# Eight expert jobs written out instead of looped over, in a two-layer encoder on one core

## The chip, the core and the metric

The kernel runs on one core of a Trainium2 chip. The metric is device time in microseconds (us) from the first to the last instruction of the program with what lies around it, taken over several executions. The engines are TensorE (PE in the rows; PEld is its weight load), VectorE (DVE), ScalarE (ACT), GpSimd (POOL) and SyncE (SP). Each has its own instruction stream and its own sequencer, and they meet only at semaphores. In the rows a "q" behind an engine (PEldq, SPq) marks what its sequencer does alone: register work, branches, waits and the issue of DMAs.

## The reference, cut to what matters

Two pre-norm layers over 256 tokens of width 1024 in f32. Layer 0 ends in a dense SwiGLU, layer 1 in a mixture of eight experts, of which each token takes two:

```python
logits = t @ w_router
top_vals, top_idx = lax.top_k(logits, 2)
gates = sum(one_hot(top_idx) * softmax(top_vals)[..., None], axis=1)
for e in range(8):
    out += gates[:, e:e+1] * ((silu(t @ e_gate[e]) * (t @ e_up[e])) @ e_down[e])
```

An expert has three matrices of 1024 x 3584 or 3584 x 1024, 42 MiB together in f32, and all of them must come from HBM once. Which tokens go to which expert is known only when the router has run on the chip.

## The kernel before, in words

The engines' streams are written by hand, one `@block` function for each engine. Layer 0, the attention of layer 1 and the router are straight code but for a loop over the dense SwiGLU. Then comes the part that the change touches.

**Jobs.** The router writes a table `jobtab` (lines 1552 to 1566). A job is up to 128 tokens of one expert. Jobs 0 to 7 are the first jobs of experts 0 to 7; an expert with more than 128 tokens gets a second job, from number 8 on. The table holds each job's expert, a flag that tells whether it has more than 64 tokens ("wide"), and the number of jobs `njobs`, which is 9 with these inputs. Jobs 2, 3 and 6 are wide, the other six are not.

**What a job does.** TensorE gathers the job's tokens by a matmul with a selection matrix, then walks through the expert's weights in 42 granules of 1 MiB: gate and up projections in four strips, and behind each strip its part of the down projection; the result is scattered back into x. `large` (wide jobs) splits each weight into a high and a low part, ScalarE the first (`split_hi`, line 971), VectorE the second (`split_lo`, line 1275), and does three matmuls for each product. `small` feeds raw weights to TensorE and needs one matmul for each; two 64-column halves run side by side.

**Order and buffers.** SyncE issues all weight loads in the order of the granules (`job_loads`, line 411). The 42 granules of a job share 12 places in SBUF (`PLACE`, line 68), so a load waits at line 423 until TensorE has used the granule that lay there before (semaphore `w_used`), and it may run up to 12 granules ahead, into the next job. TensorE waits for a granule to land (`wait_landed`, line 757) in `small`, and for its low part (line 833) in `large`.

**The loops.** Each of the four engines has one loop over the jobs: SyncE at line 432, TensorE at 938, ScalarE at 1246, VectorE at 1671. Its counter `n` is in a register, so the level of every wait in the body is worked out in registers (`n * JOBG + ...`). On TensorE, ScalarE and VectorE the body reads the flag of its job from SBUF (`read_wide`, line 288) and branches, with the code of `large` first and that of `small` behind it:

```python
with pe.Fori(0, njobs) as n:
    wide = read_wide(pe, n)
    with pe.If(wide == 1):      # line 954
        large(n, ...)
    with pe.Else():
        small(n, ...)
```

So a narrow job branches over the code of `large`, a wide job branches at its end over the code of `small`, and every job ends in a branch back to line 938.

Of the kernel before, what the change touches and what calls it, by code (L numbers as in the profile page):

```python
# [39 lines left out]
FF, NE = 3584, 8  # L40
# [9 lines left out]
JOBG = 6 * JF  # L50
NEAR = 5
NSLOT = NEAR + RAW + 1
# [44 lines left out]
def build_trunk(nc, x, positions, norm_mix, w_in, q_norm, k_norm, sink, w_fmix, g_attn_out,  # L97
                g_fourier_out, w_out, norm_ffn, ffn_gate, ffn_up, ffn_down, w_router,
                e_gate, e_up, e_down, consts, out):
    with ExitStack() as ctx:  # L100
# [225 lines left out]
        def _(sp):  # L326
# [7 lines left out]
            def used(g):  # L334

                sp.wait_ge(w_used, g + 1)
# [56 lines left out]
            def weights(e):  # L393
                w = [w_[0].rearrange("e (k p) n -> e p k n", p=P)[bass.ds(e, 1)].rearrange("e p k n -> (e p) k n")
                     for w_ in (e_gate, e_up)]
                return w + [e_down[0].rearrange("e (g p k) n -> e p g k n", p=P, k=2)[bass.ds(e, 1)]
                            .rearrange("e p g k n -> (e p) g k n")]

            def job_src(w, i):
                wg, wu, wd = w  # L400
                for s in range(STRIPS):
                    if i in DN[s]:
                        return wd[:, 4 * s + DN[s].index(i)]
                    for q, at in enumerate(GU[s]):
                        if i in (at, at + 1):
                            v = wu if i == at else wg
                            if s < 3:
                                return v[:, 2 * q:2 * q + 2, 1024 * s:1024 * (s + 1)]
                            return v[:, 4 * q:4 * q + 4, 3072:FF]

            def job_loads(n, w, granules):
                for i in granules:
                    src = job_src(w, i)
                    if isinstance(n, int) and i < NSLOT:
                        if NEAR <= i < NEAR + RAW:
                            used(moe_base - RAW + i - NEAR)
                        elif i == NEAR - 1:
                            sp.wait_ge(h_s, 24)
                        elif i == 0:
                            sp.wait_ge(h_s, 20)  # L420
                    elif i != DN[0][0]:

                        used(n * JOBG + moe_base + max(map(before_in_slot, (i, i + 1) if i + 1 == DN[0][0] else (i,))))
                    load(job_slot(i), src, slot_landed[PLACE[i]])

            def expert_of(n):
                return sp.value_load(jobtab[0:1, bass.ds(n, 1)], min_val=0, max_val=NE - 1)

            first, rest = range(NSLOT), range(NSLOT, JOBG)
            job_loads(0, weights(0), first)  # L430
            njobs = read_jobs(sp)
            with sp.Fori(0, njobs - 1) as n:
                job_loads(n, weights(expert_of(n)), rest)
                job_loads(n + 1, weights(expert_of(n + 1)), first)
            job_loads(njobs - 1, weights(expert_of(njobs - 1)), rest)

            for t in range(TT):

                sp.wait_ge(xadd_s, njobs * 4 + 2 * t + 2)
# [62 lines left out]
        def _(pe):  # L502
# [278 lines left out]
            def small(n, *around):  # L781

                def gu(s, quarters):

                    for q in quarters:
                        w = [wait_landed(n, GU[s][q] + v) for v in range(2)]
                        ks = 2 if s < 3 else 4
                        for h in range(HALVES[s]):
                            for kk in range(ks):
                                k = ks * q + kk  # L790
                                at_ = kk * 512 * HALVES[s] + h * 512
                                for v in range(2):
                                    m = mm(bank[h][v * HALFP:(v + 1) * HALFP, :], xF[:, k, :], w[v][:, at_:at_ + 512],
                                           k == 0, k == KD - 1)
                            if k == KD - 1 and h < HALVES[s] - 1:
                                m.then_inc(fh_s, 1)
                        m.then_inc(w_used, 2)

                def act_ready(s):

                    pe.wait_ge(mo.act, n * CHUNKS + 2 * s + HALVES[s])

                def act_T(s):

                    act_ready(s)
                    for h in range(HALVES[s]):
                        for b in range(4):
                            m = nc.tensor.transpose(bank[2 + h][:, b * P:(b + 1) * P], down_rows(actg[:, h, :], b), ident)  # L808
                        m.then_inc(mo.T, 1)

                def down(s):

                    pe.wait_ge(mo.lo, n * CHUNKS + 2 * s + HALVES[s])
                    for d, i in enumerate(DN[s]):
                        w = wait_landed(n, i)
                        for c in range(2):
                            for kk in range(2):
                                m = mm(bank[4 + c][kk * HALFP:(kk + 1) * HALFP, :], actF[:, 2 * d + kk, :],
                                       w[:, (2 * kk + c) * 512:(2 * kk + c + 1) * 512], i == DN[0][0], i == JOBG - 1)
                        m.then_inc(w_used, 1)  # L820

                in_order(gu, down, act_T, act_ready, *around)
# [112 lines left out]
            mix(1)  # L935
            router()
            njobs = read_jobs(pe)
            with pe.Fori(0, njobs) as n:
                wide = read_wide(pe, n)

                def scatter_last():
                    pe.wait_ge(yc_s, n * 2 + 2)
                    pe.wait_ge(gst_s, n + 1)
                    scatter(selS, ysb, 4, sca_s)

                def gather_next(half):
                    if half == 0:
                        pe.wait_ge(sel_s, n + 2)
                    gather(half, selG, gth_s)

                def y_free():
                    pe.wait_ge(xadd_s, n * 4 + 4)

                with pe.If(wide == 1):
                    pe.wait_ge(xlo_s, n * 2 + 2)
                    large(n, scatter_last, gather_next, y_free)
                with pe.Else():
                    pe.wait_ge(xlo_s, n * 2 + 2)
                    small(n, scatter_last, gather_next, y_free)
            pe.wait_ge(yc_s, njobs * 2 + 2)  # L960
            pe.wait_ge(gst_s, njobs + 1)
            scatter(selS, ysb, 4, sca_s)
# [3 lines left out]
        def _(act):  # L966
# [276 lines left out]
            njobs = read_jobs(act)  # L1243
            act.wait_ge(yz_s, 2)
            nc.scalar.activation(warm, eps, ACT.Silu)
            with act.Fori(0, njobs) as n:
                wide = read_wide(act, n)

                def y_last():
                    act.wait_ge(w_used, n * JOBG + moe_base)  # L1250
                    y_copy()

                with act.If(wide == 1):
                    large(n, y_last)
                with act.Else():
                    small(n, y_last)
            act.wait_ge(w_used, njobs * JOBG + moe_base)
            y_copy()

# [2 lines left out]
        def _(dve):  # L1262
# [405 lines left out]
            njobs = read_jobs(dve)  # L1668
            start_steps = steps[0]
            STEPS = 3  # L1670
            with dve.Fori(0, njobs) as n:
                base_v[0] = n * STEPS
                wide = read_wide(dve, n)

                def scattered(t):

                    for c in range(2):
                        dve.wait_ge(sca_s, n * 4 + 2 * t + c + 1)
                        add_x(4 + 2 * t + c, t, c, xadd_s)

                def way_back(idx):

                    select_slots(selS, tmpS, idx, gst_s, link)

                def next_way_in():

                    nc.vector.tensor_scalar(sidx, sidx, float(P), None, ALU.add)
                    link(nc.vector.tensor_scalar(iota, iota, float(P), None, ALU.add))
                    select_tokens(selG, tmpS, iota, sel_s, link)

                with dve.If(wide == 1):
                    steps[0] = start_steps
                    large(n, scattered, lambda: way_back(sidx[:, 0:1]), next_way_in)
                    assert steps[0] == start_steps + STEPS
                with dve.Else():
                    steps[0] = start_steps
                    small(n, scattered, lambda: way_back(sidx[:, 1:2]), next_way_in)
                    assert steps[0] == start_steps + STEPS
            for t in range(TT):
                for c in range(2):  # L1700
                    dve.wait_ge(sca_s, njobs * 4 + 2 * t + c + 1)
                    add_x(4 + 2 * t + c, t, c, xadd_s)
# [55 lines left out]
```

## Time and profile before

| | us |
|---|---|
| median of the 3 runs shown | 1479.82 |
| the 3 runs | 1472.72, 1479.82, 1479.97 |
| the profiled execution, its own time | 1472.96 |
| its span in the trace | 1471.1 |
| first to last instruction of the job part, about | 466 to 1466 |

The busy shares of the page are 93% for PE, 44% for DVE and 36% for ACT, and the 16 DMA engines moved 466.6 MB, 317 GB/s over the whole span. These are means over stages with different limits, so the rows are read stage by stage. Job by job, from the matmuls of the timeline: job 0 from 473 us, job 1 from 563, job 2 (wide) from 676, job 3 (wide) from 804, job 4 from 932, job 5 from 1027, job 6 (wide) from 1134, job 7 from 1264, job 8 from 1359.

### The profile page before, as it was taken

Reading aid. Unit: us, or ns where it says so; the run is one execution under the profiler, and the core shown is the slowest. Engines: PE = TensorE matmul, PEld = TensorE weight load, DVE = VectorE, ACT = ScalarE, POOL = GpSimd, SP = SyncE. Lnnn points to the kernel's source line nnn. Section 1 sums busy time; section 2 is a strip of 40 time slices with the busy share of each in tenths; the row PEclk is TensorE's granted clock in tenths of the full one; section 3 lists DMA queues with packets and bytes.
Section 4 is the critical chain, followed back from the end, with each engine's and each line's share of the span. In section 5 each row is a group of like instructions: output and inputs, shape, how many; then the busy total and the mean of one; then the engine's idle time right before and its main releaser. Section 6 shows DMA issues by size and latency. Waiting matters only on the chain.

```text
span 1471.1 us, 16933 instructions
## 1 busy us (share of the span) xinstructions
PE 1360.9 (93%) x6252; PEld 877.8 (60%) x6253; DVE 645.1 (44%) x651; ACT 531.5 (36%) x584; POOL 11.5 (1%) x24
## 2 busy tenths in 40 slices
PE   7999999998987998888999999997988999997977
PEld 5777888887775333326788788533324888533323
DVE  5655445446554200106987888300202898300200
ACT  4644443434442000005677677100002677100000
POOL 0010000000000000000000000000000000000000
PEclk9999999999996999999999999999998999999999
DMA  9276555554035999999999779999999989999996
GB/s 338 99 113 219 196 175 196 190 180 157 1 116 230 363 408 412 413 411 410 375 385 411 304 294 410 388 411 409 413 409 412 412 319 410 390 412 408 413 410 267
DMA packets 125289, 466.60 MB, mean 317 GB/s; under 512 B 7447, under 2 KB 9623, under 8 KB 107192
## 3 DMA queue, kind: packets, MB, share of 16 engines
q1 hardware_dynamic: 124112, 462.63, 80.6%
q0 software_dynamic: 1120, 3.25, 1.6%
q8 instruction: 38, 0.62, 0.2%
q14 instruction: 11, 0.09, 0.0%
q10 hardware_dynamic: 8, 0.00, 0.0%
HBM read 464.81 MB, written 1.05 MB: 317 GB/s over the span
## 4 chain that ended last, share of the span: by engine, by line
PE 72%; DMA 19%; DVE 3%; issue 2%; ACT 2%; SPq 2%; ACTq 0%; DVEq 0%
PE bank L504 69%; DMA raw<-in_e_down_dram 6%; DMA raw<-in_e_gate_dram 5%; DMA probsT<-in_e_up_dram 3%; DMA posT<-in_e_gate_dram 3%; DMA side<-in_e_gate_dram 2%; SPq L341 2%; DVE wlo L1273 1%; ACT whi L979 1%; PE bank L853 1%; PE bank L808 1%; PE bank L527 1%; PE bank L698 0%; ACT hT_hi L1017 0%; DVE hT_lo L1273 0%
## 5 line engine op out<-in xcount | busy, mean ns | idle before, releaser
L504 PE MATMUL bank<-whi,hT_hi 128*128 128x512 f32 (+1 forms) x1056 | 367.1, 396 | 18.7 <-DVE hT_lo L1273 6.9
L1273 DVE TENSOR_TENSOR wlo<-raw,whi 128x2048 fp32r<-128x2048 f32 (+1 forms) x124 | 281.4, 2274 | 122.6 <-ACT whi L979 122.1
L504 PE MATMUL bank<-raw,zs 128*64 128x512 f32 x1008 | 285.9, 604 | 15.6 <-DMA raw<-in_e_gate_dram 7.8
L979 ACT ACTIVATE whi<-raw 128x2048 fp32r<-128x2048 f32 x122 | 233.3, 1917 | 134.3 <-PE bank L504 134.3
L504 PE MATMUL bank<-wlo,hT_hi 128*128 128x512 f32 (+1 forms) x720 | 280.2, 389 | 0.0
L1273 DVE TENSOR_TENSOR probs<-bank,zs 64x512 f32<-64x512 f32 x42 | 27.7, 683 | 512.4 <-PE bank L504 392.2
L504 PEld LDWEIGHTS bank<-whi,hT_hi 128*128 128x128 f32 x1056 | 204.0, 193 | 65.6 <-issue 14.5
L504 PE MATMUL bank<-whi,actT 128*128 128x512 f32 x560 | 176.9, 392 | 0.9 <-DVE actT L1273 0.9
L504 PEld LDWEIGHTS bank<-raw,zs 128*64 128x64 f32 x1008 | 86.8, 138 | 137.7 <-issue 108.2
L504 PE MATMUL bank<-side,zs 128*64 128x512 f32 (+1 forms) x416 | 154.1, 593 | 12.3 <-DMA raw<-in_e_gate_dram 5.7
L504 PEld LDWEIGHTS bank<-wlo,hT_hi 128*128 128x128 f32 x720 | 138.6, 192 | 27.0 <-issue 0.7
L504 PE MATMUL bank<-whi,hT_lo 128*128 128x512 f32 (+1 forms) x384 | 147.0, 383 | 0.0
L1184 ACT ACTIVATE zs<-bank 64x512 f32<-64x512 f32 x42 | 25.0, 594 | 319.4 <-PE bank L504 319.4
L504 PEld LDWEIGHTS bank<-whi,actT 128*128 128x128 f32 x560 | 105.2, 188 | 23.9 <-issue 1.1
L1021 ACT ACTIVATE zs<-bank 128x256 f32<-128x256 f32 (+1 forms) x75 | 30.6, 425 | 231.6 <-PE bank L808 187.3
L504 PE MATMUL bank<-wlo,actT 128*128 128x512 f32 x280 | 109.9, 392 | 0.0
L504 PE MATMUL bank<-posT,zs 128*64 128x512 f32 x144 | 77.9, 692 | 14.0 <-DMA side<-in_e_gate_dram 14.0
L504 PE MATMUL bank<-cst,zs 128*64 128x512 f32 (+1 forms) x176 | 79.1, 594 | 8.6 <-DMA raw<-in_e_gate_dram 4.4
L504 PEld LDWEIGHTS bank<-side,zs 128*64 128x64 f32 (+1 forms) x416 | 50.2, 154 | 61.3 <-issue 59.4
L504 PEld LDWEIGHTS bank<-whi,hT_lo 128*128 128x128 f32 x384 | 72.7, 189 | 14.2
L504 PE MATMUL bank<-probsT,zs 128*64 128x512 f32 x144 | 60.8, 642 | 15.1 <-issue 7.9
L504 PE MATMUL bank<-hT_raw,zs 128*64 128x512 f32 x192 | 66.4, 597 | 2.3 <-DMA raw<-in_e_gate_dram 1.5
(167 smaller groups left out, 1108.7 us busy)
## 6 DMA issues: line engine op xcount, KB each, us to landing
raw<-in_e_down_dram SPq DMA_DIRECT2D x90, 1024.0 KB, 13.7
raw<-in_e_gate_dram SPq DMA_DIRECT2D x63, 1024.0 KB, 13.9
side<-in_e_gate_dram SPq DMA_DIRECT2D x36, 1024.0 KB, 14.0
raw<-in_e_up_dram SPq DMA_DIRECT2D x36, 1024.0 KB, 18.1
cst<-in_e_up_dram SPq DMA_DIRECT2D x27, 1024.0 KB, 12.9
side<-in_e_up_dram SPq DMA_DIRECT2D x27, 1024.0 KB, 16.8
probsT<-in_e_up_dram SPq DMA_DIRECT2D x18, 1024.0 KB, 17.4
posT<-in_e_gate_dram SPq DMA_DIRECT2D x18, 1024.0 KB, 18.1
```

The costliest lines, as they stand in the source:

```text
L341: sp.dma_start(dst, src).then_inc(done, 16)
L504: return nc.tensor.matmul(o, a, b, start=start, stop=stop)
L527: m = nc.tensor.transpose(bank[i][:, k * P:(k + 1) * P], hs[:, t, at_:at_ + P], ident)
L808: m = nc.tensor.transpose(bank[2 + h][:, b * P:(b + 1) * P], down_rows(actg[:, h, :], b), ident)
L853: m = nc.tensor.transpose(bank[6 + h][:, b * P:(b + 1) * P], down_rows(actg[:, h, :], b), ident)
L979: nc.scalar.activation(whi[:, off % SPL, :], src, ACT.Copy).then_inc(hi_ready, count)
L1021: return nc.scalar.activation(o, i, ACT.Copy).then_inc(s, 1)
L1184: nc.scalar.activation(sgate[0:HALFP, h, :], bank[h][HALFP:P, :], ACT.Silu).then_inc(mo.silu, 1)
L1273: return nc.vector.tensor_tensor(o, a, b, op)
```

## The change

The loop over the first eight jobs is unrolled in the program text: `job(n)` is called with `n` a Python integer for 0 to 7, on TensorE, ScalarE and VectorE, and SyncE's loads are written out in the same way. All semaphore levels in them become constants. The flag is still read from the table and still branched on in each copy, so each copy has its own `large` and its own `small`. Jobs from number 8 on stay in a loop, behind a test. On SyncE job 0 loads expert 0 by a constant address throughout; for the other jobs the expert's number is still read from the table. The order of the loads and what each waits for stay as they were.

```diff
--- before.py
+++ after.py
@@ -411,7 +411,7 @@
             def job_loads(n, w, granules):
                 for i in granules:
                     src = job_src(w, i)
-                    if isinstance(n, int) and i < NSLOT:
+                    if isinstance(n, int) and n == 0 and i < NSLOT:
                         if NEAR <= i < NEAR + RAW:
                             used(moe_base - RAW + i - NEAR)
                         elif i == NEAR - 1:
@@ -429,11 +429,14 @@
             first, rest = range(NSLOT), range(NSLOT, JOBG)
             job_loads(0, weights(0), first)
             njobs = read_jobs(sp)
-            with sp.Fori(0, njobs - 1) as n:
-                job_loads(n, weights(expert_of(n)), rest)
-                job_loads(n + 1, weights(expert_of(n + 1)), first)
-            job_loads(njobs - 1, weights(expert_of(njobs - 1)), rest)
-
+            job_loads(0, weights(0), rest)
+            for n in range(1, NE):
+                job_loads(n, weights(expert_of(n)), range(JOBG))
+            with sp.If(njobs > NE):
+                with sp.Fori(NE, njobs) as n:
+                    w = weights(expert_of(n))
+                    job_loads(n, w, first)
+                    job_loads(n, w, rest)
             for t in range(TT):
 
                 sp.wait_ge(xadd_s, njobs * 4 + 2 * t + 2)
@@ -935,7 +938,9 @@
             mix(1)
             router()
             njobs = read_jobs(pe)
-            with pe.Fori(0, njobs) as n:
+
+            def job(n):
+
                 wide = read_wide(pe, n)
 
                 def scatter_last():
@@ -957,6 +962,11 @@
                 with pe.Else():
                     pe.wait_ge(xlo_s, n * 2 + 2)
                     small(n, scatter_last, gather_next, y_free)
+            for n in range(NE):
+                job(n)
+            with pe.If(njobs > NE):
+                with pe.Fori(NE, njobs) as n:
+                    job(n)
             pe.wait_ge(yc_s, njobs * 2 + 2)
             pe.wait_ge(gst_s, njobs + 1)
             scatter(selS, ysb, 4, sca_s)
@@ -1243,7 +1253,8 @@
             njobs = read_jobs(act)
             act.wait_ge(yz_s, 2)
             nc.scalar.activation(warm, eps, ACT.Silu)
-            with act.Fori(0, njobs) as n:
+            def job(n):
+
                 wide = read_wide(act, n)
 
                 def y_last():
@@ -1254,6 +1265,11 @@
                     large(n, y_last)
                 with act.Else():
                     small(n, y_last)
+            for n in range(NE):
+                job(n)
+            with act.If(njobs > NE):
+                with act.Fori(NE, njobs) as n:
+                    job(n)
             act.wait_ge(w_used, njobs * JOBG + moe_base)
             y_copy()
 
@@ -1668,7 +1684,9 @@
             njobs = read_jobs(dve)
             start_steps = steps[0]
             STEPS = 3
-            with dve.Fori(0, njobs) as n:
+
+            def job(n):
+
                 base_v[0] = n * STEPS
                 wide = read_wide(dve, n)
 
@@ -1696,6 +1714,11 @@
                     steps[0] = start_steps
                     small(n, scattered, lambda: way_back(sidx[:, 1:2]), next_way_in)
                     assert steps[0] == start_steps + STEPS
+            for n in range(NE):
+                job(n)
+            with dve.If(njobs > NE):
+                with dve.Fori(NE, njobs) as n:
+                    job(n)
             for t in range(TT):
                 for c in range(2):
                     dve.wait_ge(sca_s, njobs * 4 + 2 * t + c + 1)
```

## Rows read from the trace of the kernel before

**Rows 1.** Page, the span in 40 slices of 36.8 us.

```profile
PE   7999999998987998888999999997988999997977
DMA  9276555554035999999999779999999989999996
```

**Rows 2.** Busy time by stretch; PE, PEld, DVE, ACT, POOL, then PEclk, DMA share, GB/s.

```profile
804.00:932.00 128.00, 127.84 (x576) 104.83 (x576) 106.11 (x68) 85.27 (x59) 0.00 (x0) 1.00 0.89 346
954.00:1133.00 179.00, 155.12 (x714) 58.44 (x713) 16.07 (x28) 19.05 (x35) 0.00 (x0) 0.97 1.02 409
1133.00:1264.00 131.00, 130.19 (x572) 106.84 (x572) 106.94 (x69) 85.09 (x58) 0.00 (x0) 0.98 0.97 385
```

**Rows 3.** Waits of SyncE, 804 to 932, then 954 to 1133: total, times, longest.

```profile
SPq L341 <- PE bank L504: 103.7, 30, 10.5
...
SPq L341 <- PE bank L504: 56.6, 26, 5.7
```

**Rows 4.** DMA issues at 953.2 and at 1050.0: last number, us to landing.

```profile
raw<-in_e_down_dram SPq DMA_DIRECT2D x1, 1024.0 KB, 5.7
...
raw<-in_e_down_dram SPq DMA_DIRECT2D x1, 1024.0 KB, 16.8
```

**Rows 5.** Chain that ended last, around the start of job 5: start, us, what.

```profile
1023.29 3.71 issue
...
1050.60 18.66 DMA raw<-in_e_down_dram
```

**Rows 6.** Line 833's register work in job 2; PE's costliest group in job 3.

```profile
L833 PEldq ALU_OP  x20: 32/32/36, 739.5 to 834.2; - x20
...
L504 PE MATMUL bank<-whi,hT_hi 128*128 128x512 f32 x224 | 72.0, 397 | 0.2 <-DVE wlo L1273 0.2
```

**Rows 7.** TensorE's slow branches: duration ns min/median/max, start us.

```profile
L954 PEldq COMPARE_BRANCH  x1: 3487/3487/3487, 468.3 to 468.3; - x1
...
L938 PEldq COMPARE_BRANCH  x1: 6084/6084/6084, 1019.5 to 1019.5; - x1
...
L938 PEldq COMPARE_BRANCH  x1: 6041/6041/6041, 1351.8 to 1351.8; - x1
```

**Rows 8.** DMA queues: all of the span, 672 to 800, 803 to 927 (only queue).

```profile
q8 instruction: 38, 0.62, 0.2%
...
q8 instruction: 4, 0.07, 0.2%
...
q1 hardware_dynamic: 10282, 42.63, 88.1%
```

**Rows 9.** Busy time by short stretch, columns as in rows 2.

```profile
468.00:472.00 4.00, 2.11 (x8) 0.81 (x6) 0.00 (x0) 2.26 (x3) 0.00 (x0) 1.00 0.32 125
798.00:806.00 8.00, 8.00 (x40) 6.75 (x40) 5.78 (x4) 5.21 (x7) 0.00 (x0) 1.00 1.02 409
1020.00:1030.00 10.00, 6.02 (x24) 1.84 (x20) 0.00 (x0) 1.09 (x2) 0.00 (x0) 0.83 1.02 407
...
1360.00:1370.00 10.00, 10.00 (x38) 3.44 (x36) 0.00 (x0) 0.00 (x0) 0.00 (x0) 0.77 1.02 408
```

**Rows 10.** TensorE's branch at line 954, and the matmuls that start the next job.

```profile
L954 PEldq COMPARE_BRANCH  x2: 75/124/174, 800.1 to 801.5; - x2
...
804.21 0.39 PE L504 MATMUL bank<-whi,hT_hi 128*128 128x512 f32 x1
...
L954 PEldq COMPARE_BRANCH  x2: 172/190/207, 927.7 to 929.1; - x2
...
931.89 0.64 PE L504 MATMUL bank<-probsT,zs 128*64 128x512 f32 x1
```

**Rows 11.** TensorE's read of the flag, between jobs 2 and 3.

```profile
L288 PEldq TENSOR_LOAD <-jobtab x1: 298/298/298, 800.8 to 800.8; - x1
```

**Rows 12.** The same branch on ScalarE (1253) and VectorE (1691), all jobs.

```profile
L1253 ACTq COMPARE_BRANCH  x12: 37/42/54, 471.7 to 1349.4; - x12
...
L1691 DVEq COMPARE_BRANCH  x12: 47/53/66, 472.5 to 1341.5; - x12
```

## The prediction

> **What bounds the kernel now.** I read the page's slices first. From slice 13 on, where the jobs begin, DMA stands at 9 almost throughout, with dents in slices 19, 20, 22, 23, 28 and 32, and it is there that PE stands at 9 without a break [rows 1]. So two limits take turns, and the table by stretch separates them. From 954 to 1133, where jobs 4 and 5 run, the DMA engines are full (share 1.02, 409 GB/s) and PE has idle time; in job 3, from 804 to 932, PE is busy for 127.84 of 128 us and the DMA share is 0.89; job 6, 1133 to 1264, is like it [rows 2]. In job 3 SyncE spends 103.7 of the 128 us waiting for TensorE to give a place back; from 954 to 1133 it is 56.6 of 179 [rows 3]. The third view tells whether such a wait costs anything. A load issued at 953.2 lands after 5.7 us, so next to nothing was queued ahead of it and the DMA engines had run dry; one issued at 1050.0 lands after 16.8 us, behind some 11 us of queue [rows 4]. The loads at 833.1 and 1285.5 are like the first. So TensorE sets the end from the start of job 2 (676) to 953, early in job 4, and again from the start of job 6 (1134) to 1285, early in job 7. Elsewhere in the job part the HBM stream sets it, with a queue that hides some 10 us of delay on TensorE.
>
> The chain that ended last has to be read with this in mind. It runs through 3.71 us of "issue" at 1023.29, TensorE, and then a load of 18.66 us [rows 5]. That load sat mostly in the queue, so the chain's way through TensorE there is one of two, and the slower one is the stream.
>
> **The change part by part.**
>
> *Register work.* In a wide job the wait at line 833 takes a register operation of 32 ns, 20 of them in the stretch shown; in job 3 the costliest group of matmuls had 0.2 us of idle time ahead of it in all [rows 6]. TensorE's sequencer runs ahead of its matmuls, so taking these away gives 0, bounded by 20 x 32 ns = 0.6 us for each of three wide jobs, or 2 us. On ScalarE and VectorE the like lies beside PE, which is busy for 127.84 of 128 us [rows 2]; if that cover were gone, it would be their waits that one sees. On SyncE it lies in front of the queue of loads. I take 0 to -2 us, and -1.
>
> *Branches on TensorE.* This is the step that counts. Most branches there take 0.08 to 0.25 us, but three took 3.49, 6.08 and 6.04 us [rows 7, 10]. The first is job 0's branch over the code of `large`, to code that was not met before. The other two are the back edge after jobs 4 and 7, each the first narrow job behind a wide one. Queue q8 tells what they are: it moved 38 packets of 16 KB of instructions in the span, 4 of them in job 2, the first wide job, and in job 3, the second one, there is no such queue at all [rows 8]. Code that was just run is still there; code that was not is fetched by DMA, and a branch into it waits. While DMA was light (share 0.32) the wait was 3.49 us; at a share of 1.02 it was 6.08 [rows 7, 9].
>
> The Trainium skill, page "Runtime: NRT & Kernel Launch", section "Instruction fetch mechanics", says that instructions are prefetched in sequence in blocks of 16 KiB, that a taken branch out of what is held waits for a DMA, and that kernels prefer full unrolling for this reason. The packets of 16 KB and the three waits agree; what the advice would make of this change is rival 1.
>
> In the changed program every copy is new code. A narrow job branches once, over its own `large`; a wide job branches once at its end, over its own `small`; nothing is run twice, so none of the eight targets can be held from before. Two bodies in sequence (narrow, then wide) need no taken branch: jobs 1 to 2 and 5 to 6. Job 8 in the remaining loop branches over `large` too. That makes nine waits where there were three.
>
> Where they fall decides. Jobs 0, 1, 5 and 8 wait in stretches of the stream: job 0 as now, and at the start of job 5 the present 6.08 us left the DMA share at 1.02 [rows 9], so these cost 0. What hides them is the queue of 11 us. Three places are left, all in the stretches of TensorE, with DMA full (1.02 around 800 [rows 9]), so 6.06 us, the mean of two, for a single one:
>
> (a) Job 2 to 3. The sequencer reaches the branch at 800.1, and the first matmul of job 3 starts at 804.21: a lead of 4.1 us [rows 10]. Behind the branch come the flag's read (0.30 us [rows 11]), its check and the second branch, 0.8 us together by their starts of 800.8 and 801.5, and about 0.3 us to the first matmul. Loss: 6.06 + 1.1 - 4.1 = 3.1 us; with 3.49 for the wait, 0.5.
>
> (b) Job 3 to 4. Here are two: the end of job 3's `large`, and 0.8 us later job 4's branch over its own. The lead is 931.89 - 927.7 = 4.2 us [rows 10]. The first costs 6.06. During the second the loads run out, as SyncE waits for TensorE, so it lies between 3.49 and 6.06; I take 4.8, the middle, as neither row is nearer. Loss: 6.06 + 4.8 + 1.1 - 4.2 = 7.8 us; 3.9 with both at 3.49, 9.0 with both at 6.06.
>
> (c) Job 6 to 7: the same two, 7.8 us.
>
> *Clock.* Behind the present stall at 1019 the granted clock was 0.83 over 10 us, so 3.4 us at the lower level, 1.2 GHz, which loses 1.7 us of work [rows 9]. In ten us behind the one at 1352 it was 0.77, which loses 2.3 us. I take 1.7 for each of (a), (b) and (c), 5.1; bounds 0 and 7.
>
> *Other engines.* ScalarE and VectorE get the same branches. None of their 12 each took over 66 ns, the first visits among them [rows 12], so 0; were they to wait 6 us, they would do so while TensorE waits too, and a part would show. SyncE's code has no branch in the eight jobs, and its order is kept: 0. The instruction fetches themselves go through the same DMA engines; 38 packets are 0.62 MB, or 1.5 us at 410 GB/s, and some 15 more would be 0.6 us, within the rounding.
>
> Sum: 3.1 + 7.8 + 7.8 + 5.1 - 1 = 22.8, so **+23 us**. Bounds: all waits at 3.49 and no clock loss, 0.5 + 3.9 + 3.9 - 2 = +6; all at 6.06 with the larger clock loss, 3.1 + 9.0 + 9.0 + 7 = +28. On the profiled execution's own 1472.96 the sum gives 1496. The median of the runs shown lies 6.9 us above that execution (one run is beside it, two at 1479.8), which makes 1503 against the median. No row says at which of the two levels the changed kernel's median will fall; I forecast 1499, between them.
>
> **The rivals.**
>
> 1. *Faster: the back edges.* The two stalls at 1019.5 and 1351.8 go, as these jobs are followed by sequential code, and the constants trim the rest. For it speaks the chain, which runs through both as 3.7 and 3.6 us of "issue", and it is what the skill's advice to unroll promises. Priced by the chain it gives 7.3 + 2, so 1464 by the execution, 1470 by the median. It decides if the stream does run dry in these stalls, and if forward branches into new code cost little. Against it: the DMA share of 1.02 at just this place [rows 9], the queue of 11 us [rows 4], and job 0's forward branch, 3.49 us [rows 7]. Chance 0.08.
>
> 2. *No change: the new targets are held after all*, because what is fetched reaches further ahead than I think, as ScalarE and VectorE seem to show, where even first branches stay below 66 ns [rows 12]. Then nothing happens on the path: -2 to +3 us, 1471 to 1483. Against it: TensorE's code is much longer, 4 packets for a part of one wide job [rows 8], and 3.49 us were paid for this very jump. Chance 0.14.
>
> 3. *Slower by more:* ScalarE or VectorE wait as well at their new branches. Then a wide job's first high parts come late behind TensorE's own stall, and 5 to 10 us come on top: 1501 by the execution to 1513 by the median. Rows 12 speak against it. Chance 0.07.
>
> That the change does not do what it says comes under rival 2 as well: the flag is still branched on, so the copies keep the control flow that costs, and only its constants are gained.
>
> **How the numbers follow.** The forecast, stalls on TensorE's path, has 0.71; its own range is 1479 (+6 by the execution) to 1508 (+28 by the median). The range for 8 in 10 reaches over rival 3 and leaves out rival 1 and most of rival 2: 1480 to 1512. A measurement of this kernel can tell some 0.5%, or 7.4 us, from no change; the forecast's bounds of +6 to +28 lie almost all above that, and so does rival 3. Slower by over 0.5%: 0.71 + 0.07 = 0.78. Within: 0.14. Faster: 0.08.
>
> **What would show it.** Right: branches at lines 954 of 3 to 6 us on TensorE, one in each of jobs 0, 1, 4, 5, 7 and 8 and at the end of 2, 3 and 6; packets on q8 in every job, well over 38 in all; PE gaps of 2 to 4 us between jobs 2 and 3 and of 7 to 9 behind jobs 3 and 6, with the granted clock at half behind some; the dry loads near 953 and 1285 later by the sum so far; DMA share near 1.02 in jobs 1, 5 and 8 all the same. Wrong: branches below 0.3 us there, or stalls as priced while the loads near 953 keep their time, or a stream of jobs 4 and 5 that gets shorter than 179 us for the same loads.

## The result and the profile after

The changed kernel takes **1503.0 us** (median of 4 runs, 1500.4 to 1504.32); the kernel before, run beside it, takes 1476.27 (4 runs, 1472.51 to 1479.97). The ratio is 1.018, with a 95% interval of 1.0155 to 1.0206. The profiled execution has a time of its own of 1503.41 us and a span of 1501.6; it stands 30.45 us above the one that the prediction summed against.

The page of the changed kernel, its slices and two of its DMA queues, which answer to [rows 1, 8]:

```profile
PE   7999999998987989889999999798978999797987
...
DMA  9276555553037999999898699699999989799996
...
q8 instruction: 64, 1.05, 0.3%
q14 instruction: 31, 0.25, 0.0%
```

The reader sees PE and DMA fall together in slices 25 and 34 (counted from 0; PE to 7 in both, DMA to 6 and 7), around 940 and 1280 us, where all four digits of before are 9, and 64 packets of instructions on q8 where there were 38.

TensorE's branches at line 959 (line 954 before) by stretch, in order: the start of job 0, of job 1, the end of job 2 and start of 3, the end of job 3 and start of 4, the start of job 5, the end of job 6 and start of 7, the start of job 8. The columns are minimum, median and maximum in ns, then first and last start in us:

```profile
L959 PEldq COMPARE_BRANCH  x1: 3847/3847/3847, 469.1 to 469.1; - x1
...
L959 PEldq COMPARE_BRANCH  x1: 5986/5986/5986, 563.9 to 563.9; - x1
...
L959 PEldq COMPARE_BRANCH  x2: 81/3094/6108, 802.1 to 809.0; - x2
...
L959 PEldq COMPARE_BRANCH  x2: 5992/6417/6842, 934.4 to 941.2; - x2
...
L959 PEldq COMPARE_BRANCH  x1: 6058/6058/6058, 1038.7 to 1038.7; - x1
...
L959 PEldq COMPARE_BRANCH  x2: 6048/6392/6735, 1278.2 to 1285.0; - x2
...
L959 PEldq COMPARE_BRANCH  x1: 6092/6092/6092, 1383.1 to 1383.1; - x1
```

These are nine long branches where there were three [rows 7]. What they do to the matmuls is in TensorE's timeline; it lists the first matmul of jobs 3, 4 and 7 with the idle time before it in brackets:

```profile
809.23 0.48 PE L507 MATMUL bank<-whi,hT_hi 128*128 128x512 f32 x1 [2.85 <-issue]
...
948.18 1.09 PE L507 MATMUL bank<-probsT,zs 128*64 128x512 f32 x1 [9.47 <-issue]
...
1291.87 1.09 PE L507 MATMUL bank<-probsT,zs 128*64 128x512 f32 x1 [9.39 <-issue]
```

Before, jobs 3 and 4 began at 804.21 and 931.89 with no such gap [rows 10]. The busy times by stretch (columns as in rows 2) show where it is lost, and where not:

```profile
564.00:574.00 10.00, 6.78 (x26) 2.33 (x24) 0.00 (x0) 1.08 (x2) 0.00 (x0) 0.84 1.03 408
...
676.00:686.00 10.00, 8.86 (x33) 7.24 (x34) 7.78 (x5) 6.68 (x6) 0.00 (x0) 0.83 1.03 409
...
810.00:820.00 10.00, 10.00 (x39) 8.11 (x38) 5.24 (x3) 4.31 (x3) 0.00 (x0) 0.84 0.71 261
943.00:953.00 10.00, 4.82 (x12) 1.64 (x14) 0.00 (x0) 0.00 (x0) 0.00 (x0) 0.50 0.18 63
1038.00:1048.00 10.00, 6.76 (x26) 2.18 (x27) 0.00 (x0) 1.47 (x3) 0.00 (x0) 0.86 1.03 408
1288.00:1298.00 10.00, 6.13 (x16) 2.06 (x18) 0.00 (x0) 0.00 (x0) 0.00 (x0) 0.51 0.06 18
1383.00:1393.00 10.00, 6.14 (x24) 2.10 (x22) 0.00 (x0) 1.09 (x2) 0.00 (x0) 0.85 1.03 408
```

Behind the two large stalls the DMA share is 0.18 and 0.06: SyncE waits for places (its longest wait from 948 to 1148 is 15.1 us, where [rows 3] have 5.7), so the stream stops with TensorE. Behind the branches at the starts of jobs 1, 5 and 8, just as long for a single one, it is 1.03, and they cost nothing. The clock is at its lower level, 1.2 GHz, throughout the first row of a large stall (0.50), and TensorE was busy in it for 4.82 us, so 2.4 us of work are lost there; by the second row of that kind (0.51, 6.13 us busy) it is 3.0, and by the one behind job 3's start (0.84) 1.6. By the row at the start of job 2 (0.83, 8.86 us busy) it is another 1.5. The sum is 2.85 + 9.47 + 9.39 = 21.7 us of stalls, 7.0 of clock behind them and 1.5 at job 2: 30.2, against 30.45 measured between the two profiled executions.

The loads that run into an empty queue, early in jobs 4 and 7 [rows 4], are issued at 971.93 and 1316.14, where they were at 953.24 and 1285.54: 18.7 and 30.6 us later. The first of them in the list of DMA issues:

```profile
raw<-in_e_down_dram SPq DMA_DIRECT2D x1, 1024.0 KB, 4.9
```

### The profile page after: what moved, and what is told of

Same layout as the page of the kernel before. It is cut to its first block, busy times and chain, and to the rows that moved or that the text cites. A ratio compares the mean times of both kernels' runs of the same rounds, so it can differ in the third digit from the quotient of the medians.

```text
span 1501.6 us, 15830 instructions
## 1 busy us (share of the span) xinstructions
PE 1371.7 (91%) x6252; PEld 885.6 (59%) x6253; DVE 644.9 (43%) x651; ACT 532.1 (35%) x584; POOL 11.5 (1%) x24
## 4 chain that ended last, share of the span: by engine, by line
PE 70%; DMA 20%; DVE 4%; issue 2%; ACT 2%; SPq 2%; ACTq 0%; DVEq 0%
PE bank L507 67%; DMA raw<-in_e_down_dram 7%; DMA raw<-in_e_gate_dram 6%; DMA probsT<-in_e_up_dram 3%; DVE wlo L1289 2%; SPq L341 2%; DMA posT<-in_e_gate_dram 1%; DMA side<-in_e_gate_dram 1%; ACT whi L989 1%; DMA probsT<-in_e_down_dram 1%; PE bank L856 1%; PE bank L811 1%; PE bank L530 1%; PE bank L701 0%; ACT hT_hi L1027 0%
## 5 line engine op out<-in xcount | busy, mean ns | idle before, releaser
L1031 ACT ACTIVATE zs<-bank 128x256 f32<-128x256 f32 (+1 forms) x75 | 30.6, 425 | 230.6 <-PE bank L811 186.5
L507 PE MATMUL bank<-probsT,zs 128*64 128x512 f32 x144 | 67.1, 690 | 35.3 <-issue 29.2
L507 PE MATMUL bank<-posT,zs 128*64 128x512 f32 x144 | 84.1, 740 | 14.4 <-DMA side<-in_e_gate_dram 14.4
```

What stands on the lines that cost most here:

```text
L507: return nc.tensor.matmul(o, a, b, start=start, stop=stop)
L1031: return nc.scalar.activation(o, i, ACT.Copy).then_inc(s, 1)
```

## The experiments

Of e6 and e9 there is one execution each; the others were timed several times beside the kernel before, whose median was then 1474.65 us (e1, e3, e4, e5) or 1474.43 (e2, e7, e8).

**e1: TensorE alone back in its loop.** The other three engines keep their written-out jobs.

```diff
-            for n in range(NE):
+            with pe.Fori(0, njobs) as n:
                 job(n)
-            with pe.If(njobs > NE):
-                with pe.Fori(NE, njobs) as n:
-                    job(n)
```

> The changed kernel with TensorE alone put back into its loop over all jobs; ScalarE, VectorE and SyncE keep their written-out copies. Theory (the cost is TensorE's branches into code that is not held, at the starts of jobs 3, 4 and 7): three long branches on TensorE as in the kernel before (one of about 3.5 us at job 0, two of about 6 us behind jobs 4 and 7), no PE gap over 3 us at the starts of jobs 3, 4 and 7, time 1472 to 1481, ratio 0.997 to 1.003. Rival 1 (the copies on the other three engines cost as well, by their own fetches or branches): 1485 or more. Rival 2 (constant waits on the other engines gain something that TensorE's stalls hid): below 1470.

It took 1475.53 us (10 runs), ratio 1.001 (0.9992 to 1.0028), with 38 packets on q8. The nine back edges of its loop, line 965:

```profile
L965 PEldq COMPARE_BRANCH  x9: 85/218/6221, 562.9 to 1460.4; - x9
```

The median is 218 ns; two are long, at 1022.5 and 1353.1, as before [rows 7], and TensorE has no idle time at the starts of jobs 3, 4 and 7. So the whole loss lies in TensorE's code. The constants and the new code of ScalarE, VectorE and SyncE neither gain nor lose anything that can be measured.

**e2: the reverse, TensorE alone written out in the kernel before.**

```diff
-            with pe.Fori(0, njobs) as n:
+            def job(n):
...
+            for n in range(NE):
+                job(n)
+            with pe.If(njobs > NE):
+                with pe.Fori(NE, njobs) as n:
+                    job(n)
```

> The kernel before with TensorE's loop alone written out; ScalarE, VectorE and SyncE keep their loops and register waits. My theory: the whole loss is TensorE's, so the nine long branches and the gaps of 3, 9.5 and 9.5 us at jobs 3, 4 and 7 are all there, and the time is that of the changed kernel, 1499 to 1506, ratio 1.015 to 1.021. Rival, that the longer code of the other engines or SyncE's new order of instructions carries a part of it: at most half of the loss, 1475 to 1490.

1505.33 us (4 runs), ratio 1.0199 (1.0151 to 1.0246); the gaps at jobs 3, 4 and 7 were 2.74, 9.47 and 9.41 us. The rival, at most half of the loss, is out.

**e3: TensorE written out without the branches.** It knows for jobs 0 to 7 which are wide, so it fits these inputs alone; job 8 keeps its flag.

```diff
+                if isinstance(n, int):
+                    body(n in (2, 3, 6))
+                else:
+                    wide = read_wide(pe, n)
...
```

> The changed kernel, in which TensorE's first eight copies neither read the flag nor branch: jobs 2, 3 and 6 are written as wide, the others as narrow, which fits these inputs alone. The code is still straight and new at each job, so it is fetched all the same. Theory: no TensorE branch over 1 us but the one into job 8, no PE gap over 3 us at the starts of jobs 3, 4 and 7; the queue of instruction packets still moves far more than the 38 packets of before; time 1472 to 1480, ratio 0.995 to 1.002. Rival 1 (the fetching of new code costs, by traffic on the DMA engines or by late prefetch, not the branches): 1490 or more. Rival 2 (the gain that unrolling promises is there and was only hidden by the branches): 1465 or less.

1475.56 us (10 runs), ratio 1.001 (0.9993 to 1.0027), 46 packets on q8, one long branch (job 8's), and no idle time of TensorE at the starts of jobs 3, 4 and 7. New code that is run straight through costs nothing that can be measured here; a branch past code costs. Two of the three long branches of before, those of jobs 0 and 5, are gone as well, and the kernel is no faster for it: they were hidden.

**e7: the narrow body ahead of the wide one.** The same code and the same number of copies, with the branches in other places.

```diff
-                with pe.If(wide == 1):
+                with pe.If(wide == 0):
                     pe.wait_ge(xlo_s, n * 2 + 2)
-                    large(n, scatter_last, gather_next, y_free)
+                    small(n, scatter_last, gather_next, y_free)
                 with pe.Else():
                     pe.wait_ge(xlo_s, n * 2 + 2)
-                    small(n, scatter_last, gather_next, y_free)
+                    large(n, scatter_last, gather_next, y_free)
```

> The changed kernel with the two bodies of TensorE's copies in the other order, narrow ahead of wide. A wide job now branches at its start, over the narrow code, and a narrow job at its end, over the wide code. By my theory the long branches move: two in a row between jobs 1 and 2 and between jobs 5 and 6, one between jobs 2 and 3, none between 3 and 4 and between 6 and 7, and one at the end of each of jobs 0, 4, 7. The stalls of 9.5 us at the starts of jobs 4 and 7 are gone, the one of 3 us at job 3 stays, and new ones of 9 to 10 us stand at the starts of jobs 2 and 6. As the wide jobs bound TensorE from their start, these cost what they last less the queue that hides them, 3 to 9 us each: 1484 to 1502, ratio 1.006 to 1.019. If the stream's queue hides all of the stalls at 2 and 6: 3 us and its clock, 1478 to 1482. If the wide body costs time by where it lies and not by its branches: as the changed kernel, 1503, with gaps at jobs 4 and 7.

1491.12 us (4 runs), ratio 1.012 (1.0083 to 1.0157). Its branches at the end of job 1 and start of job 2, at the start of job 3, and at the start of job 4:

```profile
L959 PEldq COMPARE_BRANCH  x2: 6053/6394/6736, 670.4 to 677.2; - x2
...
L959 PEldq COMPARE_BRANCH  x1: 6095/6095/6095, 810.6 to 810.6; - x1
...
L959 PEldq COMPARE_BRANCH  x1: 68/68/68, 941.3 to 941.3; - x1
```

The first matmuls of jobs 2 and 6 in its timeline:

```profile
684.14 0.77 PE L507 MATMUL bank<-whi,hT_hi 128*128 128x512 f32 x1 [10.09 <-issue]
...
1153.19 0.77 PE L507 MATMUL bank<-whi,hT_hi 128*128 128x512 f32 x1 [10.14 <-issue]
```

The stalls went where the branches went, and jobs 4 and 7 start without one. In the kernel before, jobs 2 and 6 started with gaps too, of 3.39 and 3.40 us, behind VectorE; the first of them:

```profile
676.49 0.50 PE L504 MATMUL bank<-whi,hT_hi 128*128 128x512 f32 x1 [3.39 <-DVE hT_hi L1273]
```

So the new stalls add 6.7 each; with 2.66 us at job 3 that makes 16.1, before any change of clock, and 16.7 was measured. It is a better order for the written-out form, and still slower than the loop.

**e6: light DMA.** Loads of jobs 1 and up bring a quarter of each granule.

```diff
...
+                    else:
+                        src, dst = src[:, 0:GW // 4], dst[:, 0:GW // 4]
+                    load(dst, src, slot_landed[PLACE[i]])
```

> The changed kernel, but each load of jobs 1 and up brings a quarter of its granule and leaves the rest as it lay, so three quarters of the weights' traffic is left out and the DMA engines are lightly used; its time does not compare. The long branches stay, nine of them. If the price of one is set by the DMA engines' load, as the 3.49 us at job 0 against 6.06 us later made me think: 3.4 to 4.5 us for a branch by itself, under 5 for the second of a pair. If it is set by something else, such as the number of packets that a target needs: 6.0 us and 6.7 us as in the changed kernel.

Its branches (line 966) at the start of job 1, at the end of job 2, at the end of job 3, at the start of job 4, and at job 5:

```profile
L966 PEldq COMPARE_BRANCH  x1: 6031/6031/6031, 563.1 to 563.1; - x1
...
L966 PEldq COMPARE_BRANCH  x1: 3716/3716/3716, 779.1 to 779.1; - x1
...
L966 PEldq COMPARE_BRANCH  x1: 3578/3578/3578, 907.4 to 907.4; - x1
...
L966 PEldq COMPARE_BRANCH  x1: 4584/4584/4584, 911.7 to 911.7; - x1
...
L966 PEldq COMPARE_BRANCH  x1: 3307/3307/3307, 1000.3 to 1000.3; - x1
```

The stretches of the first three, columns as in rows 2:

```profile
560.00:570.00 10.00, 6.77 (x43) 3.83 (x43) 0.00 (x0) 1.85 (x4) 0.00 (x0) 0.99 0.93 298
774.00:784.00 10.00, 9.60 (x60) 8.29 (x59) 6.85 (x6) 6.23 (x7) 0.00 (x0) 1.00 0.21 56
904.00:917.00 13.00, 8.21 (x46) 6.64 (x46) 0.31 (x1) 1.85 (x4) 0.00 (x0) 0.91 0.22 58
```

With three quarters of these loads left out, the time of 1403.74 us does not compare. At a DMA share of 0.93 a branch takes 6.03 us, at 0.21 it takes 3.72, and others of this run went down to 3.26, a little under the band I gave. So the price of a single branch is some 3.3 to 3.8 us with lightly used DMA engines, and the loads in their queues make it 6. The trace shows where the time goes: in the changed kernel the packet on q8 that a single branch waits for starts 3.5 to 3.6 us after the branch (jobs 1 to 8), at the low share of e6 0.9 to 1.0 us after it, and in both the branch ends 2.3 to 2.7 us later. So what the loads add is the wait before the packet. The second of a pair costs about 1.0 us more than the first here too (4584 against 3578, 4356 against 3264).

**e4 and e5: fewer copies.** TensorE writes out two jobs, or four, and loops over the rest.

```diff
-            for n in range(NE):
+            for n in range(2):
                 job(n)
-            with pe.If(njobs > NE):
-                with pe.Fori(NE, njobs) as n:
+            with pe.If(njobs > 2):
+                with pe.Fori(2, njobs) as n:
```

> The changed kernel with only jobs 0 and 1 written out on TensorE and jobs 2 to 8 in its loop. Theory (only branches in TensorE's own stretches cost): of the long branches only the one at the end of job 2, over code that the loop has not met, is exposed; 3 us of PE gap and up to 2 us of lower clock, so 3 to 6 us above the kernel before, 1476 to 1485; long branches also at jobs 0 and 1 and behind the first narrow job after a wide one, which cost nothing. Rival (each long branch costs its length, wherever it lies): two or three more than before at 6 us each, +12 to +18.

> The changed kernel with jobs 0 to 3 written out on TensorE and jobs 4 to 8 in its loop. Theory: the branch at the end of job 2 and the two between jobs 3 and 4 are exposed, those between jobs 6 and 7 go to code that jobs 4 and 5 have just run and are short. So (a) + (b) remain of the whole, 4 to 5 us + 12 to 14 us: +16 to +19 over the kernel before, 1489 to 1497, some 12 us below the changed kernel; the start of job 7 has no PE gap over 3 us. Rival (the cost grows with the number of copies or the bytes fetched): half of the changed kernel's loss, about +14, and job 7 starts with a gap like job 4.

Both missed. e4 took 1509.86 us (4 runs), ratio 1.0244 (1.0216 to 1.0272), e5 1503.68 (4 runs), ratio 1.0199 (1.0173 to 1.0225). In e5 job 7, in the loop, starts after a gap of 10.74 us, where my theory had none over 3; the gaps at jobs 3 and 4, each behind a copy, are 2.74 and 9.57. In e4's loop the job behind each wide one stalls: the first matmuls of jobs 3, 4 and 7 come after gaps of 10.40, 10.74 and 10.53 us, larger than in the fully written-out kernel, and line 968, the back edge, has these seven branches:

```profile
L968 PEldq COMPARE_BRANCH  x7: 82/6127/7317, 809.8 to 1496.2; - x7
```

This is the same loop that in e1 went around in 218 ns. Two things differ: where the loop lies in TensorE's code, and which job went through it first.

**e8: the loop moved, the order kept.** e1 with two copies ahead of the loop that are never run.

```diff
+            with pe.If(njobs > NJ - 2):
+                job(0)
+                job(1)
             with pe.Fori(0, njobs) as n:
                 job(n)
```

> This is e1 (TensorE back in its loop over all jobs, the other engines written out) with two copies of the job's code put ahead of TensorE's loop behind a test that never holds, so that they are never run. The order in which jobs run through the loop is as in e1; only the loop's place in TensorE's code is that of e4. If the place decides whether the loop's code is held from one job to the next: two long branches in a row at the ends of wide jobs as in e4, TensorE gaps of 10 us at the starts of jobs 3, 4 and 7, some 59 packets on q8, about 1510 us, ratio 1.02 to 1.03. If the order decides (which job went through the loop first), as the rival has it: branches at the starts of jobs 0, 5 and 8 alone, no gap above 3.3 us at jobs 3, 4 and 7, 1475 us, ratio 1.00.

1518.85 us (4 runs, 1511.85 to 1522.7), ratio 1.0308 (1.0272 to 1.0344), 56 packets on q8, gaps of 10.51, 10.63 and 10.83 us at jobs 3, 4 and 7. The jobs run through the loop in the order of e1, so the order does not decide. But the jump over the two copies is a difference of its own: it is a long branch (4.72 us at 468.4), job 0's own branch behind it takes 4.28, and job 0's first matmul comes after a gap of 7.34 us, where e1 has 3.11, behind ScalarE. Job 2 starts at 681.73 against 676.65 in e1, so nearly 5 us of the loss arise there, ahead of the stalls in question. The rest of what lies above my 1510 stays open; the profiled execution, at 1511.85, is the lowest of the four.

**e9: the loop moved by a little.** e1 with 32, 64 or 96 matmuls that are never run.

```diff
+            with pe.If(njobs > NJ - 2):
+                for i in range(32):
+                    mm(bank[5][:, 0:NE], hTf[:, i % KD, 0:P], wr[:, i % KD, :], True, True)
             with pe.Fori(0, njobs) as n:
```

> e1 with 32 matmuls that are never run ahead of TensorE's loop, some 64 instructions or a quarter of a packet of 16 KB (at the 256 instructions that a packet holds by the count of instructions run between two of them). If where the loop lies against these packets decides whether a wide job's code is held, some of this kernel and the two with 64 and 96 matmuls show what e8 shows: two long branches in a row at the ends of wide jobs, gaps of 10 us at jobs 3, 4 and 7, over 50 packets on q8; and others of them show what e1 shows. This one is the least moved: no gap above 3.3 us at jobs 3, 4 and 7, 36 to 40 packets. Rival, that it needs thousands of instructions ahead of the loop (the two copies of e4 and e8), whatever its place: none of the three shows the gaps.

> As the kernel with 32, moved by some 128 instructions, half a packet. By the place in the packet: gaps of 10 us at jobs 3, 4 and 7, or none, with the one with 96 on the same side or further; I take it that this one already shows them. By the rival: no gap above 3.3 us, 36 to 40 packets.

> As the kernel with 32, moved by some 192 instructions, three quarters of a packet. By the place in the packet: gaps of 10 us at jobs 3, 4 and 7 and over 50 packets, if this is the stretch of places in which the wide job's code needs one packet more. By the rival: no gap above 3.3 us, 36 to 40 packets.

The back edge behind job 2, and the packets of q8 over the span, in the kernel moved by 32:

```profile
L968 PEldq COMPARE_BRANCH  x1: 7277/7277/7277, 807.8 to 807.8; - x1
...
q8 instruction: 54, 0.88, 0.3%
```

by 64:

```profile
L968 PEldq COMPARE_BRANCH  x1: 221/221/221, 801.9 to 801.9; - x1
...
q8 instruction: 39, 0.64, 0.2%
```

by 96:

```profile
L968 PEldq COMPARE_BRANCH  x1: 7422/7422/7422, 807.4 to 807.4; - x1
...
q8 instruction: 55, 0.90, 0.3%
```

One execution of each took 1512.66, 1474.08 and 1510.08 us, and one of the kernel before beside them 1472.26. The gaps at jobs 3, 4 and 7 are 10.44 to 10.73 us with 32 and with 96, and there is none with 64. The jump over the 32 takes 0.24 us, so what makes the gaps is not a jump as long as e8's. The rival is out: 32 matmuls that are never run cost 40 us, and another 32 give them back. My two guesses of which of the three would show it (not the first, but the second) were both wrong, so the place decides by a rule that I can't state.

## Why the prediction was right, and where it was off

*What bounds, and what hides.* The single branches at jobs 1, 5 and 8 are as long as the other single ones and cost nothing, and the DMA share stays at 1.03 beside them; the queue hides them, as forecast. Job 0's, 3.85 us, costs nothing either, but the reason given, a queue of 11 us, is not what hides it: the first matmul there waits for ScalarE (2.91 us in the changed kernel, 3.12 before), and when two long branches fall there, in e8, job 2 starts nearly 5 us later. e3 takes three of these four away and gains nothing. The stretch of jobs 4 and 5 kept its length: from the dry load at 971.93 to job 6's first matmul it is 179.9 us, and it was 180.4 before. One reading of [rows 1] was off: within the jobs the DMA digits dip at 22, 23 and 32 alone, not at 19, 20 and 28 as well; the argument goes by [rows 2] and holds without them.

*Register work, -1 us.* Not seen. e1 and e3 have constants on three and on all four engines, and both stand at a ratio of 1.001; their intervals, from 0.9992 and 0.9993 on, just leave room for 1 us. The count of 20 operations was taken from a stretch over parts of two wide jobs; one wide job has 26 or 27 of them, so the bound is 2.6 us and not 2.

*Where the long branches fall.* Nine were named, job by job, and these nine are there, no other. e1, e2, e3 and e7 show that they alone make the loss, and rivals 1, 2 and 3 fall with them: no gain from the back edges, no target held, and no branch of ScalarE or VectorE above 74 ns, as [rows 12] had it:

```profile
L1264 ACTq COMPARE_BRANCH  x12: 38/45/54, 472.8 to 1379.6; - x12
...
L1709 DVEq COMPARE_BRANCH  x12: 47/56/74, 473.6 to 1371.4; - x12
```

*A single branch, 6.06 us.* 5.99 to 6.11 in the changed kernel from job 1 on, and e6 shows that the DMA load is what raises it from 3.3 to 3.8. Stall (a) was put at 3.1 us and is 2.85.

*The second of a pair, 4.8 us.* This is the mis-sized term: 6.84 and 6.74. I reasoned that the loads run out while it waits. The DMA engines' own busy share from 940 to 946, in 40 parts, shows when they did:

```profile
DMA  9899999999999899989999998965333321211400
```

They are full until 943.9, some 2.7 of the 6.84 us into the branch at 941.2, and nearly idle after that. So the loads did run out, and still the branch took longer than a single one at full load. In e7 they do not run out: over the second branches at 677.2 and 1146.2 the DMA share is 1.02 and 1.03, and these take 6.74 and 6.81. In e6, at a low share, the second costs 1.0 to 1.1 us more than the first. So the second of a pair is not cheaper than a single branch but dearer, by 0.7 to 1.1 us in these three kernels, and I should have taken the first one's 6.06 and added to it. One row bears on the reason: the trace has two packets of instructions at once in the branch at 941.2, from 943.82 and 943.84, of 1.84 and 2.09 us, where most by themselves take 0.9 to 1.1, and most single branches have one. That the second packet is the cause is a reading of these rows, and no run isolated it. Stalls (b) and (c) were put at 7.8 and came to 9.47 and 9.39; with the measured branches the same sum gives 9.7 for both, so the rest of it held to 0.3 us.

*Clock, 5.1 us.* 7.0 behind the three stalls. After 9.4 us of idle TensorE the lower level lasted longer (0.50 and 0.51 over ten us) than after the shorter stalls of before that I took it from (0.83 and 0.77). The 1.5 at job 2 were not forecast; e1's profiled execution has a granted clock of 0.66 in the ten us from 675.4 and takes 1474.44, so it is no price of the change.

*The sum.* +22.8 was forecast, +30.45 is the difference of the two profiled executions, a little above my bound of +28, and +26.7 that of the medians. From 22.8 to 28.7, which is the 30.2 of the account above without job 2's clock, it is 3.0 for the stalls, 1.9 for the clock and 1 for the register work. That the level came out near is in part luck: the kernel before took 1476.27 beside this one, not the 1479.82 of its three runs, so the 1503 that the working gave against that median met the measured 1503.0 by two errors of some 4 us that cancel, and 1499 lay close by a choice between two levels.

*One step was true of this kernel and not of loops.* "Code that was just run is still there" is what [rows 8] show for job 3. e4, e5, e8 and e9 show that it holds for the loop of before at its place, and not for the same loop at some others.

The Trainium skill, page "Runtime: NRT & Kernel Launch", section "Instruction fetch mechanics", says that a taken branch out of what is held stalls until a DMA brings its target, and that kernels prefer full unrolling where they can. The stall agrees with the traces here: nine branches of 3.85 to 6.84 us, and 64 packets on q8 where there were 38. Unrolling took the stalls away in e3 alone, where the branches are gone too, and at no gain in time (1.001); the changed kernel kept them.

## What to carry to other kernels

Writing out this loop paid nothing, as the branches inside it stayed: each copy turned a branch into code that was just run into one into code that must be fetched, 3.3 to 3.8 us with lightly used DMA engines and 6 with busy ones. Before pricing such a stall, look at what bounds at that point: here four of nine were hidden, three by the HBM stream and one beside ScalarE's work, and a change of order alone (e7) gave back some 10 us of the loss. When a small edit of TensorE's code ahead of a loop moves the time by 2 or 3%, look at its long branches and at q8 before looking for a reason in the edit itself.

## What the runs showed of the hardware that I had not expected

The place of a loop in TensorE's code (some 2,050 instructions, by the trace's count of some 846 run in a narrow job and 1,214 to 1,219 in a wide one) decides whether a wide job's code is held from one job to the next: 1474 us or 1510 to 1513 (e9) for jobs run by the same instructions, with back edges of 0.2 or 7.3 to 7.4 us. Moving it by 0 or 64 matmuls left it held, by 32, 96 or two or four whole copies did not; which places are good, and by what rule, stays open. The kernel before lies at a good one. At a bad one it would probably be slower than the changed kernel (e9's one execution of 1512.66 against 1503.0), and the same change would have looked like a gain.
